# Twelve small matmuls of the GLA stage's filling work placed between dense tiles instead of in one row

**Trace summary.** One profiled execution on the slowest core, in us unless ns is written; L12 is line 12 of the kernel. 1 busy time (PEld: TensorE's weight loads), 2 busy tenths in 40 slices (PEclk: granted clock), 3 DMA queues, 4 the chain that ended last, 5 costly groups with the idle time before them and its releaser, 6 DMA issues. The chain is left out here.

```text
span 2923.5 us, 31450 instructions
## 1 busy us (share of the span) xinstructions
PE 2777.9 (95%) x10377; PEld 1646.9 (56%) x10378; DVE 1056.0 (36%) x1639; ACT 574.6 (20%) x1073; POOL 811.7 (28%) x1004
## 2 busy tenths in 40 slices
PE   7997999998899799999999998999999999999996
PEld 3564888875576556666666555544444444444443
DVE  3334233313776288752111165322222222222224
ACT  3213333323344110002000140111111111111112
POOL 2000122201342000000000003555656555565553
PEclk8999999988999899999999999999999999999998
DMA  6520000111001111211210320588777788888874
GB/s 237 229 90 25 15 23 15 31 39 44 15 15 39 50 33 33 72 33 34 92 33 18 131 94 10 212 257 278 246 244 232 250 287 283 277 277 264 279 253 142
DMA packets 162802, 382.19 MB, mean 131 GB/s; under 512 B 24595, under 2 KB 111711, under 8 KB 134793
## 3 DMA queue, kind: packets, MB, share of 16 engines
q1 hardware_dynamic: 130449, 311.52, 29.8%
q0 software_dynamic: 32256, 69.33, 10.1%
HBM read 339.65 MB, written 72.94 MB: 141 GB/s over the span
## 5 line engine op out<-in xcount | busy, mean ns | idle before, releaser
L2518 PE MATMUL ps<-big 128*128 x1536 | 677.3, 594 | 5.5 <-SPq L2445 4.7
L2518 PEld LDWEIGHTS ps<-big 128*128 128x128 f32 x1536 | 285.1, 191 | 329.2 <-issue 329.2
L2470 POOL DMA_INDIRECT big<-u_rows,big x384 | 393.0, 1024 | 170.3 <-issue 87.9
L1707 PE MATMUL ps<-big 128*128 128x352 f32 x1152 | 347.0, 461 | 11.5 <-DMA big<-in_w_branch 11.5
L2528 PE MATMUL ps<-big 128*128 x768 | 345.4, 592 | 0.8 <-ACT big L2582 0.8
L1707 PEld LDWEIGHTS ps<-big 128*128 128x128 f32 x1152 | 219.9, 191 | 135.3 <-DMA big<-in_w_branch 12.4
L2623 DVE SCALAR_TENSOR_TENSOR big<-big,ps 128x256 f32<-128x256 f32 x96 | 64.0, 667 | 633.1 <-ACT big L2572 632.9
L2528 PEld LDWEIGHTS ps<-big 128*128 128x128 f32 x768 | 145.9, 190 | 184.2 <-issue 184.2
L842 PE MATMUL ps<-big 128*128 128x352 f32 x576 | 207.1, 466 | 1.7 <-DMA big<-in_w_in 1.7
L2486 POOL DMA_INDIRECT y_rows<-big x96 | 155.8, 1623 | 120.4 <-issue 70.5
L1266 PE MATMUL ps<-big 128*128 128x352 f32 x576 | 182.3, 466 | 5.4 <-DVE big L1481 2.7
(11 more groups left out here) (551 smaller groups left out, 3114.1 us busy)
## 6 DMA issues: line engine op xcount, KB each, us to landing
big<-in_exp_w_gate SPq DMA_DIRECT2D x64, 1024.0 KB
big<-in_exp_w_up SPq DMA_DIRECT2D x64, 1024.0 KB
big<-in_exp_w_down SPq DMA_DIRECT2D x64, 1024.0 KB
big<-in_ada_w SPq DMA_DIRECT2D x24, 1024.0 KB, 8.5
big<-in_w_in SPq DMA_DIRECT2D x48, 512.0 KB, 3.8
big<-in_w_in SPq DMA_DIRECT2D x6, 1024.0 KB, 5.0
big<-in_w_branch SPq DMA_DIRECT2D x24, 256.0 KB, 4.2
big<-u_rows,big POOLq DMA_INDIRECT x384, 5.3
```

The costliest lines, as they stand in the source:

```text
L1707: ins = pe.matmul(ps[:, c, 0:CW], ring_g[:, q % 2, j, :], k.hT[:, j, c * CW:(c + 1) * CW], start=(j == 0), stop=(j == KT - 1))
L2470: g.indirect_dma_start(out=x_rows[:, u, x * 256:(x + 1) * 256], out_offset=None, in_=u_quarters, in_offset=bass.IndirectOffsetOnAxis(idx_i ...
L2518: ins = pe.matmul(ps[:, 2 + u, :].rearrange("p (g f) -> p g f", f=FF), xT[:, u, j, :], gate_up[:, j], start=(j == 0), stop=(j == KT - 1))
```

**Starting point.**

| what | before |
| --- | --- |
| median of 3 runs | 2929.88 us (2929.24 to 2934.42) |
| the profiled execution's own time | 2925.23 us |
| its span | 2923.5 us |
| TensorE matmul busy, share of the span | 2777.9 us, 95% |
| VectorE busy | 1056.0 us, 36% |
| ScalarE busy | 574.6 us, 20% |
| GpSimd busy | 811.7 us, 28% |
| mean granted TensorE clock | 0.971 |

**Computes.**

```python
def gated_rmsnorm(o, w, z):
    B_, L, H, d = o.shape
    zf = z.reshape(B_, L, H, d).astype(F32)
    y = o * lax.rsqrt(jnp.mean(o * o, axis=-1, keepdims=True) + EPS) * w.astype(F32) * jax.nn.silu(zf)
    return y.reshape(B_, L, H * d).astype(z.dtype)
...
    o_a, dn_S = gated_delta_rule(q, k, v, beta, g, dn_S0)
    o_a = gated_rmsnorm(o_a, dn_norm_w, dn_z)

    log_a = jax.nn.log_sigmoid((glr @ gla_gate_w + gla_gate_b).astype(F32)) / GLA_TAU
    o_b, gla_S = gla_recurrence((gq * (GLA_DK ** -0.5)).reshape(B_, L, GLA_HEADS, GLA_DK),
                                gk.reshape(B_, L, GLA_HEADS, GLA_DK),
                                gv.reshape(B_, L, GLA_HEADS, GLA_DV),
                                log_a.reshape(B_, L, GLA_HEADS, GLA_DK), gla_S0)
...
    ca, cg = jnp.split(conf_in, 2, axis=-1)
    cv, conf = causal_dwconv(ca * jax.nn.sigmoid(cg), conf0, conf_dw_w, conf_dw_b)
```

**Change tried.** The order of the units after the first ones is changed; nothing is computed otherwise. Before, six `z` tiles, twelve spreads, then `sig`/`glu` in pairs. After, three `z` tiles, then one dense tile (the last three `z`, the first two `sig`), each followed by two or three spreads; then `glu` 0 and 1 of the first group, `sig` 2, `glu` 2, and the pairs as before. The second hunk replaces the awaited count of a `glu` by that of its own `sig`, which no longer stands right before it.

```diff
     first_units = len(units)
-    units += [("z", m, c) for m in (2, 3) for c in three]
-    units += [("spread", h, c) for h in range(H) for c in three]
-    for j in range(CFC):
+    spreads = [("spread", h, c) for h in range(H) for c in three]
+    units += [("z", 2, c) for c in three]
+    for n, dense in enumerate([("z", 3, c) for c in three] + [("sig", 0, c) for c in range(2)]):
+        units += [dense] + spreads[5 * n // 2:5 * (n + 1) // 2 if n < 4 else len(spreads)]
+    units += [("glu", 0, 0), ("glu", 0, 1), ("sig", 0, 2), ("glu", 0, 2)]
+    for j in range(1, CFC):
         for c in three:
             units += [("sig", j, c), ("glu", j, c)]
...
                     else:
-                        v.wait_ge(by_act, nth[u - 1])
+                        v.wait_ge(by_act, drains("sig", y, c))
                         v.tensor_tensor(glu[:, y, CFK + c * CW:CFK + (c + 1) * CW], ps[:, bank, 0:CW], sig[:, (y * NCH + c) % 2, :], ALU.mult)\
                          .then_inc(by_dve, 1)
```

**Effect.** Change in run time: +0.59%.

| | before | after |
| --- | --- | --- |
| median | 2930.02 us (6 runs) | 2948.81 us (6 runs) |
| lowest to highest | 2928.2 to 2934.42 | 2945.29 to 2955.33 |
| span of the profiled execution | 2923.5 us | 2945.8 us |
| granted TensorE clock over the span | 0.971 | 0.966 |

The ratio is 1.0059, 95% interval 1.0047 to 1.0071: slower, by 13.8 to 20.8 us.

What follows compares the result with a forecast made beforehand. TensorE was taken to bound the stage: about 28 us idle instead of 11.8, less the 17 us to win, is 11 us slower; low clock adds about 5, so +16 us. Predicted 2945 us, between 2932 and 2957.

Steps and rivals of the forecast that it cites:

- About 17 us is all that the change can win: Row of spreads on TensorE: 11.8 us idle plus roughly 5 us of low clock is the most to gain.
- The first pair comes where VectorE is late: Second chunk's first half: two spreads need the late reciprocal, the next tile their drain; TensorE idles about 11 us, turns likewise later.
- The second half, about 7 us: Second chunk's second half: a group's third spread waits for mask and sum behind one dense tile and two spreads, about 7 us.
- 2 us at the chunk's end, 1 to 2 and about 5 in the third chunk: Further TensorE idle time: 2 us ending the second chunk, then in the third 1 to 2 and about 5 where glu follows spreads.
- The sum: 28 us of idle time instead of 11.8, and the low clock "as now": All TensorE waits together: about 28 us idle instead of 11.8, with the clock held low again for about 5 us.
- Later chunks are full, so nothing is won back: Chunks after the spreads: TensorE is full there, so the loss stays at +16 us.
- The other side, that dense tiles cover mask and sum: Strongest opposing case: VectorE drains in time, idle time and low clock go, 17 us won, 2913 us; over 0.2% faster: chance 0.11.

**Why the prediction was right.**

The cause of the measured outcome: with the spreads put between the dense tiles, TensorE comes to dense tiles whose PSUM bank still holds a spread, and VectorE drains most spreads only behind the mask and sum of the chunk's half, about 6 us of its time. From the reciprocal that the spreads read to the fourth chunk's first turns (the transposes that hand half a chunk on; all spreads are done by then) TensorE is idle 24.14 us instead of 13.92, and as the clock falls in these stretches (granted 0.84 instead of 0.91) the same matmuls take 69.07 us instead of 62.66: 10.2 + 6.4 = 16.6 us. The medians went from 2930.02 to 2948.81 us. With the same order of units and VectorE draining its spreads ahead of mask and sum (and the product of `z` behind them, as it was) the kernel took 2928.17 us, ratio 0.9989 (0.9974 to 1.0005) to the kernel before. That the new order then costs nothing against the old one is not shown, as the old order was not run with the earlier draining.

Step by step:

- **"About 17 us is all that the change can win."** The row of spreads did cost this: 11.8 us of waits and the low clock behind them. None of it was won, as the waits were for VectorE and went with the spreads to their new places.
- **The first pair comes where VectorE is late: 11 us idle, turns 11 us later.** The mechanism was right in each part: the spreads waited 4.1 us for the reciprocal, the tile behind them 5.0 us for mask and sum. That is 9.2 us, not 11. The turns came 13.9 us later, as the 24 matmuls of this half also took 12.1 us instead of 7.4, at a granted clock of 0.68 instead of 1.00. With this pair alone moved forward the last turns of the stage were 8.0 us late, and the kernel's ratio to before was 1.0022 (1.0007 to 1.0038).
- **The second half, about 7 us.** Measured 5.3 us behind mask and sum (6 were forecast for it) and 1.9 us that the prediction had not seen, so that the sum of 7.2 fits by luck. The 1.9 us: a spread behind a dense tile and one spread needs the dense tile's bank, and ScalarE was still at its decays. A table load of 1.28 us stands ahead of their exponential, and one more ahead of Silu. The Trainium skill, "ScalarE: Activation LUTs", section "What ACT_TABLE_LOAD costs", gives 1283 ns for the load, which the trace shows, and 1380 ns more for a drain; here the activation follows the load at once (779.59 + 1.28, next at 780.88) and no such drain is seen.
- **2 us at the chunk's end, 1 to 2 and about 5 in the third chunk.** Measured 2.1, 0.8 and 4.9 us. The last one weighs most: it falls in a half that had no wait before, which went from 10.21 to 18.25 us. With the later groups alone (first pair put to the second group) the ratio was 1.0024 (1.0008 to 1.0041), last turns 7.9 us late. By these single traces half of the delay is the first pair's and half the later groups'. Of the later ones it is the last group's, since the second half of the second chunk (5.6 us more) and the first half of the third (5.9 us less) cancel. The change, too, takes 5.9 us less than before in the half where the row had its last wait of 5.1 us (19.61 against 25.49).
- **The sum: 28 us of idle time instead of 11.8, and the low clock "as now".** Here the terms were off and cancelled, and that the total came out near the measured one is luck. The prediction's own terms (11, 7, 2, 1 to 2, and 5) add up to 26 or 27, not 28; measured are 24.1. It counted 11.8 us for before and left out the level matmuls' wait of 2.1 us for the mask, so the idle time there was 13.9. It grew by 10.2 us, not by 16; but the low clock was not as before, it cost 6.4 us more. In the row it slowed spreads and one set of level matmuls; between tiles it slows the 10 to 16 dense matmuls that stand behind each wait and ahead of the next turns.
- **"Later chunks are full, so nothing is won back."** So it was: behind the spreads each half takes the same time in both kernels, 14.29 or 10.21 us (one 13.17), to the last turns. Another 2.8 us came behind those, with TensorE busy 28.87 us instead of 25.85 at a lower clock (0.66 against 0.71); the kernel with VectorE draining first and the product behind, 2.0 us early at those turns, shows 2.7 of them as well, so they are not put down to the delay.
- **The other side, that dense tiles cover mask and sum.** A tile can do so only for the spread right in front of it, whose bank the unit right behind the tile needs. The third spread of a group and the tile behind a group need the bank of the spread two places before, with only one small step between. The order with all groups one tile later, which spares the reciprocal's half, still ended at a ratio of 1.0028 (1.0014 to 1.0042).

The order of `sig` and `glu`, also part of the diff, does nothing that can be told from noise: ratio 0.9996 (0.9983 to 1.0010) with it alone.

**What to carry to other kernels.**

With two banks used in turn, a unit waits for the drain of the one two places before it, whatever that is; so before small units are put between large ones, look at where the draining engine's own program drains them, not at how long it takes. A wait costs more where work that others hang on stands behind it: judge a place by the longest serial stretch after it, and count the low clock that follows the wait into its price. Here it was enough to move the drain rather than the work; but everything chained to the drain moves too: with two lines the product of 4.8 us came along (ratio 1.0016, 1.0000 to 1.0032), and had to be put back behind mask and sum.

**What was not expected of the hardware.**

The low clock was nearly two fifths of the delay: 6.4 of 16.6 us. After an idle stretch with little work in it, 4.1 and 5.0 us of waiting around two spreads, twelve matmuls of 352 columns took 6.81 us; with the second of the two waits gone they took 4.05. The Trainium skill, "TensorE: Matmul & The Clock Gate", section "What's actually happening", says that the throttled state is the default and activity releases it; the granted clock of 0.84 and 0.91 in the two windows agrees in kind, the idler kernel having the lower one.

How much is lost to it changes between traces of like work. The third chunk's first half took 25.49 us before and 23.88 with only the order of `sig` and `glu` changed, with the same steps and the same last wait in it, at a granted clock of 0.85 and 0.88; and the stretch from the last turns to the next stage took 39.4 us in three of the eight traces and 42.0 to 42.7 in the other five, whether the kernel was late or early there. So single traces carry about 3 us of such luck (an estimate from these pairs), and the split of the delay between the groups is no finer than that.
